# Two output stages of a decoder block read their residual rows into four buffers instead of two

### Which function is being tuned?

```python
h = rms_norm(x, norm_gain)
proj = h @ w_in                                   # 1024 -> 4352 columns
pool_u, pool_z, q, k, v, attn_z, gate_logits = split(proj)
pool_branch = (pooled(pool_u) * silu(pool_z)) @ w_branch_pool
attn_branch = (window_attention(rope(q), rope(k), v, sinks) * silu(attn_z)) @ w_branch_attn
gates = sigmoid(gate_logits)
merged = gates[0] * pool_branch + gates[1] * attn_branch
x = x + merged @ w_out                            # the residual add
return rms_norm(x, final_gain)
```

### What was edited?

For the last two steps (s = 2 and 3) `stage_o` takes four buffers: the two `ro` and two more of the same size, which are the halves of `hT[s % 2]` read as float32. All four loads of the step are emitted at the start of the stage, in tile order. The loads into `hT` wait for the last matmuls of `stage_m(s)` that read it. Steps 0 and 1 are as before. The amount of data moved and all arithmetic are the same.

```diff
--- before.py
+++ after.py
@@ -685,25 +685,45 @@
             if s == 0:
                 tap("mT0", mT[:, :, :], b_mT)
 
+        b_ro_x = [[B(f"rox{i}_{k}") for k in range(2)] for i in range(2)]
+
+        def ro_bufs(s):
+            lst = [(ro[0][:, :], b_ro[0], []), (ro[1][:, :], b_ro[1], [])]
+            if s >= NS - 2:
+                ext = hT[s % 2][:, :, :].rearrange("p k w -> p (k w)").bitcast(F32)
+                for k in range(2):
+                    lst.append((ext[:, k * 1024:(k + 1) * 1024], b_ro_x[s % 2][k], b_hT[s % 2]))
+            return lst
+
         def stage_o(s):
             junk = sg0[:, :].bitcast(BF16)
             pend = None
-
-            def epilogue(ri, i, t):
-                op("dve", lambda e: e.scalar_tensor_tensor(out=ro[ri][:, :], in0=ro[ri][:, :], scalar=st[:, i:i + 1],
+            bufs = ro_bufs(s)
+            four = len(bufs) == 4
+
+            def epilogue(rap, brb, i, t):
+                op("dve", lambda e: e.scalar_tensor_tensor(out=rap, in0=rap, scalar=st[:, i:i + 1],
                                                            in1=fg[:, :], op0=ALU.mult, op1=ALU.mult),
-                   reads=[b_ro[ri], b_st[i], b_fg], writes=[b_ro[ri]])
+                   reads=[brb, b_st[i], b_fg], writes=[brb])
                 bo = B(f"out{s}_{t}")
                 b_out.append(bo)
                 r0 = s * W + t * 128
-                op("pool", lambda e: e.dma_start(out=out_c[r0:r0 + 128, :], in_=ro[ri][:, :]),
-                   reads=[b_ro[ri]], writes=[bo], dma=True)
-
+                op("pool", lambda e: e.dma_start(out=out_c[r0:r0 + 128, :], in_=rap),
+                   reads=[brb], writes=[bo], dma=True)
+
+            if four:
+                for t in range(4):
+                    rap, brb, extra = bufs[t]
+                    load(rap, x_rows(s, t), [brb] + extra)
             yield
             for t in range(4):
-                ri = cnt["ro"] % 2
-                cnt["ro"] += 1
-                load(ro[ri][:, :], x_rows(s, t), [b_ro[ri]])
+                if four:
+                    rap, brb, _ = bufs[t]
+                else:
+                    ri = cnt["ro"] % 2
+                    cnt["ro"] += 1
+                    rap, brb, _ = bufs[ri]
+                    load(rap, x_rows(s, t), [brb])
                 yb = alloc2()
                 for half in range(2):
                     for kc in range(8):
@@ -717,12 +737,12 @@
                             pend = None
                         yield
                 Y = ps[:, yb * 512:(yb + 2) * 512]
-                op("dve", lambda e, Y=Y, ri=ri: e.scalar_tensor_tensor(out=ro[ri][:, :], in0=Y, scalar=0.5,
-                                                                       in1=ro[ri][:, :], op0=ALU.mult, op1=ALU.add),
-                   reads=[b_bank[yb], b_bank[yb + 1], b_ro[ri]], writes=[b_ro[ri]])
+                op("dve", lambda e, Y=Y, rap=rap: e.scalar_tensor_tensor(out=rap, in0=Y, scalar=0.5,
+                                                                         in1=rap, op0=ALU.mult, op1=ALU.add),
+                   reads=[b_bank[yb], b_bank[yb + 1], brb], writes=[brb])
                 rel(yb, yb + 1)
-                i = rstd_of(ro[ri][:, :], [b_ro[ri]], junk, [b_sg0])
-                pend = (ri, i, t)
+                i = rstd_of(rap, [brb], junk, [b_sg0])
+                pend = (rap, brb, i, t)
                 yield
             epilogue(*pend)
             yield
```

### What does the profiler show before the change?

One profiled execution on the slowest core, in us unless ns is written; L12 is line 12 of the kernel. 1 busy time (PEld: TensorE's weight loads), 2 busy tenths in 40 slices (PEclk: granted clock), 3 DMA queues, 4 the chain that ended last, 5 costly groups with the idle time before them and its releaser, 6 DMA issues.

```text
span 498.1 us, 7123 instructions; the slowest of 8 cores (494.2 to 498.1 us)
## 1 busy us (share of the span) xinstructions
PE 425.2 (85%) x2322; PEld 196.1 (39%) x2322; DVE 248.7 (50%) x351; ACT 176.8 (35%) x283; POOL 141.3 (28%) x202
## 2 busy tenths in 40 slices
PE   0086789879999998999999989999999877999840
PEld 0062344333444444444444444444444333444320
DVE  1041666766566626584666446654544454322233
ACT  2431555523473325323654243332433222212010
POOL 5200342511355222222345232214142511232121
PEclk9997899999999999999999999999999997999895
DMA  8999499998031000541040002420000014200042
GB/s 169 243 228 200 64 180 178 164 170 153 1 118 52 2 0 2 185 160 37 2 170 0 2 0 94 161 86 0 1 1 2 2 70 182 86 0 1 0 154 100
DMA packets 18772, 42.57 MB, mean 85 GB/s; under 512 B 1328, under 2 KB 7088, under 8 KB 18736
## 3 DMA queue, kind: packets, MB, share of 16 engines
q0 software_dynamic: 11824, 21.63, 22.1%
q1 hardware_dynamic: 6912, 20.49, 12.7%
HBM read 46.97 MB, written 8.39 MB: 111 GB/s over the span
## 4 chain that ended last, share of the span: by engine, by line
PE 70%; DMA 10%; DVE 7%; issue 5%; POOL 4%; ACT 2%; DVEq 0%; ACTq 0%; POOLq 0%; SPq 0%
PE ps L349 38%; DMA sb_w_in<-w_in_l 8%; PE ps L710 8%; PE ps L666 6%; PE ps L671 6%; PE ps L395 4%; PE ps L430 3%; PE ps L366 3%; PE ps L450 1%; DMA sb_ro<-x_c 1%; DMA out_c<-sb_ro 1%; DVE sb_ro L693 1%; POOL sb_mT L682 1%; PE ps L532 1%; DVE sb_qkf L371 1%
## 5 line engine op out<-in xcount | busy, mean ns | idle before, releaser
L349 PE MATMUL ps<-sb_hT,sb_w_in 128*128 128x512 bf16 (+1 forms) x968 | 220.5, 377 | 4.0 <-DMA sb_w_in<-w_in_l 4.0
L349 PEld LDWEIGHTS ps<-sb_hT,sb_w_in 128*128 128x128 bf16 x968 | 90.9, 99 | 115.6 <-issue 21.3
L682 POOL TENSOR_TENSOR sb_mT<-sb_sg 128x512 bf16<-128x512 f32 x32 | 42.6, 1330 | 140.2 <-DVE sb_sg L678 108.0
L710 PE MATMUL ps<-sb_w_out,sb_mT 128*128 128x512 bf16 x256 | 63.0, 399 | 8.9 <-POOL sb_mT L682 3.7
L674 DVE SCALAR_TENSOR_TENSOR sb_sg<-sb_sg,ps 128x512 f32<-128x512 f32 x32 | 21.9, 683 | 48.9 <-PE ps L666 48.9
L655 ACT ACTIVATE sb_sg<-ps 128x512 f32<-128x512 f32 x32 | 19.1, 596 | 73.4 <-POOL sb_mT L682 44.7
L440 DVE TENSOR_TENSOR sb_PT<-sb_PT,sb_msk 128x1024 bf16<-128x1024 bf16 x32 | 26.7, 833 | 34.4 <-ACT sb_PT L434 34.3
L301 ACT ACTIVATE sb_sg<-sb_ro 128x1024 bf16<-128x1024 f32 x16 | 16.9, 1057 | 71.6 <-DVE sb_ro L720 65.8
L710 PEld LDWEIGHTS ps<-sb_w_out,sb_mT 128*128 128x128 bf16 x256 | 25.4, 102 | 41.2 <-issue 17.7
L434 ACT ACTIVATE sb_PT<-ps 128x1024 bf16<-128x1024 f32 x32 | 32.6, 1020 | 13.2 <-PE ps L430 13.1
L303 POOL TENSOR_SCALAR sb_st<-sb_st 128x1 f32<-128x1 f32 x33 | 6.6, 199 | 103.9 <-ACT sb_sg L301 56.4
(11 more groups left out here) (80 smaller groups left out, 460.0 us busy)
## 6 DMA issues: line engine op xcount, KB each, us to landing
sb_ro<-x_c SPq DMA_DIRECT2D x20, 512.0 KB, 3.7
out_c<-sb_ro POOLq DMA_DIRECT2D x16, 512.0 KB, 3.0
sb_xa<-x_c SPq DMA_DIRECT2D x12, 512.0 KB, 5.4
sb_w_in<-w_in_l POOLq DMA_DIRECT2D x4, 1024.0 KB, 42.4
sb_w_in<-w_in_l POOLq DMA_DIRECT2D x2, 2048.0 KB, 37.8
sb_w_out<-w_out_l POOLq DMA_DIRECT2D x1, 2048.0 KB, 55.6
sb_cs<-cosT SPq DMA_DIRECT2D x4, 256.0 KB, 4.4
sb_sn<-sinT SPq DMA_DIRECT2D x4, 256.0 KB, 4.8
```

Of the source, the lines that this page charges most:

```text
L349: op("pe", lambda e, kc=kc: e.matmul(bank(bk, n), lhsT=w_in[:, kc, c0:c0 + 128], rhs=hT[hi][:, kc, 0:n], start=(kc == 0), stop=(kc == 7)), ...
L682: op("pool", lambda e, oc=oc: e.tensor_tensor(out=mT[:, oc, :], in0=sg0[:, :], in1=sg1[:, :], op=ALU.add), reads=[b_sg0, b_sg1], writes=[b ...
L710: op("pe", lambda e, kc=kc, half=half, yb=yb, t=t: e.matmul(bank(yb + half), lhsT=mT[:, kc, t * 128:(t + 1) * 128], rhs=w_out[:, kc, half ...
```

### What were the times without the change?

| quantity | value |
|---|---|
| median of 3 executions | 501.1 us (500.87 to 502.17) |
| the profiled execution, its own time | 499.66 us |
| span of its slowest core (core 6) | 498.1 us |
| spans of the eight cores | 494.2 to 498.1 us |
| mean granted TensorE clock of the cores | 0.965 to 0.976 |
| busy: TensorE / VectorE / ScalarE / GpSimd | 85% / 50% / 35% / 28% |
| chain of waits that ended last | PE 70%, DMA 10%, DVE 7%, issue 5%, POOL 4% |
| loads of x into `ro` (L248) | 20 of 512 KB, 3.7 us from issue to landing |
| stores of `ro` (L699) | 16 of 512 KB, 3.0 us from issue to landing |

### Did it help?

New time over old: 0.990, so faster.

| | before | after |
|---|---|---|
| median | 501.29 us (10 executions) | 496.77 us (9 executions) |
| ratio | 1 | 0.990, 95% interval 0.9882 to 0.9918 |
| profiled execution, its own time | 499.66 us | 495.88 us |
| span of its slowest core | 498.1 us (core 6) | 494.4 us (core 1) |
| spans of the eight cores | 494.2 to 498.1 us | 487.3 to 494.4 us |

Among each kernel's executions one of over 544 us is a disturbed one and is left out of the ratio. The kernel became 1.0% faster: of 501.3 us the interval makes 4.1 to 5.9 us.

A forecast was written before the change was run, and what follows sets the result against it. TensorE was taken to set the pace over most of the span, with VectorE's load waits deciding two stages. Waits of 1.9 and 2.7 us plus 1.2 us of clock make 5.8 us, from 501.1 to 495.3 us, range 492.6 to 497.4.

The forecast's parts named there:

- The wait of stage 2: Output stage 2, third tile's addition waiting for its load: without it TensorE starts its fourth tile about 1.9 us sooner.
- The wait of the last stage: Last stage, third addition waiting 2.64 us for its load: that wait goes and the last store comes 2.7 us sooner.
- The clock: Stage 2, fourth tile: less idle time before it could keep TensorE's full clock, worth 2.8 us, counted as 1.2 us.
- The way to a slower kernel: Slowest core: new timing drops the clock in three more tiles, 2.8 us each, giving 504.9 us; chance of slower 0.02.
- The rival, that stage 2's wait and clock make the whole gain: Stage 2's 1.9 us wait and 2.8 us of clock make the gain, the last stage next to nothing; no chance given.

### Why was the prediction right, and which of its terms was not?

The forecast, 495.3 us, was the 501.1 us of the kernel before less three gains: 1.9 us for a wait in output stage 2, 2.7 us for one in the last stage, and 1.2 us of TensorE's clock. "Touched part" below is the stretch from the first output matmul of stage 2 to the end of the last scaling, and a mean is that of eight cores in one profiled execution.

**The main cause.** The kernel became faster (501.29 to 496.77 us, ratio 0.990, interval 0.9882 to 0.9918) because VectorE no longer waits for the residual rows of a stage's third tile. Before, those rows could be loaded only when the first tile's store had left their buffer, and both transfers, over 3 us each, stood in a row: in the last stage of core 6 the store was issued at 474.90, the load at 478.27, and the addition began at 481.88, 2.7 us after VectorE could have begun it: 479.15, as the addition follows the start of the scaling before it (477.95) by 1.20 us where nothing else holds it. The store and the load in the timeline before:

```profile
474.90 0.62 POOL L699 DMA_DIRECT2D out_c<-sb_ro  x1 [2.09 <-DVE sb_ro L693]
...
478.27 5.39 SPq L248 DMA_DIRECT2D sb_ro<-x_c  x2
```

With four buffers in stage 2 alone the kernel was 0.4 to 2.3 us faster, with four in the last stage alone 1.3 to 4.4 us (2.8 at the ratio).

The Trainium skill, page "DMA: Bandwidth & Descriptors", section "Anatomy of one DMA — SWDGE (gpsimd) path", gives about 2.0 us fixed plus bytes over 436 GB/s for one transfer; as an estimate that is 3.2 us for 512 KB. By this the traces nearly agree, with 3.0 to 3.4 us for the stores.

**The wait of stage 2, put at 1.9 us: right.** TensorE's idle time before the fourth tile fell from 3.35 us in the mean of eight cores to 1.31 us: 2.04 us. (On core 6, from which the forecast was made, it fell from 3.11 to 1.31 us, 1.80.) The way was the forecast one: the addition that waited for its load stood in VectorE's order ahead of the attention step that frees a pair of PSUM banks for TensorE. It also reached the end in full, as forecast: where no clock was lost, from the start of the fourth tile to the last stage's first matmul it took 47.6 us before and after.

**The wait of the last stage, put at 2.7 us: right.** From the last stage's first matmul to the end, with the clock's share taken off, it took 26.32 us before in the mean (26.90 - 0.58) and 23.69 after (25.38 - 1.69): 2.63 us. The two waits make 4.67 us of the 4.68 us by which the touched part of the program became shorter in the mean.

**The clock, put at 1.2 us: wrong, in the mean of the eight cores it was 0.0.** The step that failed is that a shorter idle time before stage 2's fourth tile gives back clock time and leaves the rest of the program alone. The first half held. With 3.1 to 3.6 us of idle time that tile ran slow on four cores of eight (1.12 us in the mean, not the 2.8 of the slowest core, from which the forecast was made); with 1.31 us it ran at full clock on all eight. But the last stage's first tile, which lost its clock on three cores before (0.58 us in the mean), lost it on all eight after the change: 1.69 us each. Before it stood 1.70 us in the mean (1.12 + 0.58), after it 1.69 us. The idle time there was 2.35 us both times and was not touched by the change.

That the two means agree is not shown to be more than chance. Core by core they differ: the change gave back 1.0 to 2.7 us of clock on the four cores that had lost any (2.7 on core 6, the one that the forecast looked at), and cost 1.69 us on the other four. The metric counts the slowest core, and the timed gain of 4.1 to 5.9 us holds both the 4.7 us of the two waits and the forecast's 5.8 us, so the times alone do not decide how much clock the metric gained. That the forecast came out in its range is owed to the two waits: without the clock term it would have been 496.5 us, nearer to the measured 496.77. The way to a slower kernel that the forecast named, a clock lost in further tiles, did come about, but with one tile on five more cores, at 1.69 us and not 2.8 each.

The Trainium skill, page "TensorE: Matmul & The Clock Gate", section "Wait — 56ns, not 53.3ns?", states a start-to-start time of 426.7 ns for 512 columns at 1.2 GHz and 215.7 ns at 2.4 GHz. The traces nearly agree: in the kernel before, the slow tile's weight loads on core 6, one to each matmul, start 0.43 us apart, and 64 matmuls at full clock take 13.97 us, 0.218 us each.

```profile
414.27 0.15 PEld L710 LDWEIGHTS ps<-sb_w_out,sb_mT 128*128 128x128 bf16 x1 [0.28 <-issue]
...
414.70 0.15 PEld L710 LDWEIGHTS ps<-sb_w_out,sb_mT 128*128 128x128 bf16 x1 [0.28 <-issue]
```

**What the two runs with one stage each say of the clock.** Stage 2 alone changed: the last stage's first tile slow on seven cores of eight. The last stage alone changed: on two of eight. So the loss in the last stage goes with the changed stage 2, about 45 us ahead. That the idle time of 2.35 us is needed for it is shown: with four buffers in both stages and ten matmuls put into that idle time no core lost its clock there, and the touched part was 1.67 us shorter on all eight cores than with the change alone. The kernel took 494.18 us, ratio 0.9865 to the kernel before, where the change alone has 0.990. Why the same idle time costs the clock on three cores before and on all eight after is open.

**The rival, that stage 2's wait and clock make the whole gain, is out:** it needed 4 to 5 us from stage 2 alone (measured: 0.4 to 2.3) and at most 1 us from the last stage alone (measured: 1.3 to 4.4).

**Why the slowest core did not gain its 7.3 us.** In the profile before, core 6 was the slowest. Its touched part took 97.41 us, and after the change every core takes 90.12. But the slowest core after, core 1, reached the first output matmul of stage 2 at 398.06 us, and core 6 before at 394.55. The moments at which the eight cores get there differ by 4 us in the profile before (393.4 to 397.4) and by 7 us in the one after (391.0 to 398.1), in a part that the change leaves alone. With these 3.5 us the gain on the slowest core of the two profiles is 3.8 us. The means over the cores, 4.68 us, fit the measured 4.1 to 5.9 us.

**How many buffers.** The forecast said nothing of the number. With three buffers a stage the kernel took 495.61 us, ratio 0.9892 to the kernel before, and the touched part took 90.12 us on seven cores, as with four. There the fourth tile is the one that goes back to the first tile's buffer. On core 7 its addition comes 9.2 us after the first tile's store is issued (473.56 and 482.78), and the store and the load behind it take 6.7 of these, which leaves 2.5 us to spare.

### What carries over to other kernels?

Where a buffer is loaded, worked on and stored, count the store and the next load in a row against the time from that store to the next use of the buffer: here some 7 us of transfers stood against 4.3 us, which left 2.7 us of waiting; one more buffer hid all of it, and the next one hid nothing. Dead buffers of an earlier stage can serve, read as another type. Take a clock loss not from one core but from all of them and through to the end of the program: idle time taken out in one place ended the loss there, another came up behind it, and the mean loss stayed as large until the idle time at that second place was filled.

### What did the runs show of the hardware?

- With 1.31 us of idle time before it, the fourth tile of stage 2 ran at full clock on 32 cores of 32 (the change, stage 2 alone, three buffers, filled gap). With the idle time as it was before the change, 3.1 to 3.9 us, it was slow on 7 of 15 (the kernel before, the last stage alone). On the sixteenth the third tile had run slow, after 2.06 us of idle time, and the fourth, after 1.80 us, did not.
- That third tile came after 2.06 us of idle time on all 48 cores of the six kernels and ran slow on this one alone. So idle time of the same length kept the clock in one case and lost it in another, and a shorter one (2.06 us) lost it where longer ones (3.1 us and more) kept it.
- With 2.35 us of idle time before it, the first tile of the last stage ran slow on 23 cores of 24 where stage 2 had been changed, and on 5 of 16 where it had not. With 0.19 us it was slow on none of 8. On each of the 23 the loss was 1.69 us, though the cores came to that stage up to 7 us apart.
- After the change the touched part is equal on all eight cores within 0.02 us (90.11 to 90.13), where it spread over 4.6 us before (92.84 to 97.41). The spread was the clock of two tiles: with each core's loss taken off, 92.8 to 93.3 us are left.
- Ten matmuls whose result nobody reads shortened the touched part by 1.67 us: they took 2.32 us and filled an idle time of 2.35 us.
